# A hybrid sparse-attention and convolution layer on eight cores: narrower first chunks, column-split first panels, two result buffers, and eight x tiles transposed by DMA

## The chip, the cores and the metric

One Trainium2 chip, eight cores. Every core runs the same program on its own data: cores 2b and 2b+1 share batch b, each computing 1024 of its 2048 positions. The cores exchange nothing. The metric is device microseconds of the slowest core for one execution.

## The reference

The layer normalises x, projects it to 19,504 columns, and feeds two mixers whose outputs are gated and merged:

```
hn   = rmsnorm(x, norm_g)                       # x: (4, 2048, 2048) float32
proj = hn @ w_in + b_in                         # w_in: (2048, 19504)
q, kc, vc, ks, vs, kw, vw, g_nsa, z_attn, u, c_c, c_b, z_conv, g_merge = split(proj)
kcb, vcb = compress_blocks(kc), compress_blocks(vc)        # 127 blocks of 32 positions, small MLP
o_cmp, p_cmp = compressed_attention(q, kcb, vcb)
idx   = select_blocks(p_cmp)                    # the best 8 of 32 blocks of 64 keys, per query
o_sel = selected_attention(q, ks, vs, idx)
o_win = window_attention(q, kw, vw)             # last 512 keys
o_attn = sum of the three, gated by sigmoid(g_nsa)
y_attn = (o_attn * silu(z_attn)) @ p_attn
y_conv = (short_conv(u, c_b, c_c) * silu(z_conv)) @ p_conv
y   = sigmoid(g_merge)[0] * y_attn + sigmoid(g_merge)[1] * y_conv
out = rmsnorm(x + y @ w_o, final_g)
```

There are 16 query heads of 128 in 4 groups, each group with one key and value head.

## The kernel before, in words

**Data.** `x` comes in 16 tiles of 128 positions x 2048 channels (1 MiB each). After normalisation each tile is wanted with channels on the partitions: own positions go to `hown`, the others to `hctx`, both parts of the tensor `hT`. `order` (L303) says which position block is the tt-th tile. Weights come in panels of 256 columns, 16 row blocks of 128 (2 MiB in float32). The first four panels, the columns of `kc` (panels 0, 1) and `vc` (panels 2, 3), are fetched by SP as float32 in two halves of eight row blocks each (`staged`, L1214) and turned to bf16 by ScalarE (`cast`, L653); all later ones are fetched and converted by GpSimd's queue (`load`, L1149). Stage 0 and 2 use the same space, which is also where the last context tiles go; `staged(2, half)` therefore waits for a cast of panel 0.

**First stage.** For each x tile: SP loads it (`tile`, L1209; from the fifth tile on it waits until the tile four before has been normalised), ScalarE takes the sum of squares and the root (`stat_ops`, L641), VectorE takes the reciprocal and scales the row (`normed`, L829), TensorE transposes it in 16 blocks of 128x128 into PSUM (`transposes`, L402), and VectorE multiplies by the gain into `hT` (`gained`, L838, two halves of eight blocks). VectorE runs these in one order by hand: `normed(tt + 1)` ahead of `gained(tt)`, except for tiles in `GATED`, where it comes after. TensorE starts with 80 matmuls of the identity on itself (`keep_busy`, L500), then does transposes of four tiles with 24 more such matmuls behind each.

Then come the chunks of `kc` and `vc`. A chunk is one weight column block of 128 against up to 512 positions: 16 matmuls that add up over the row blocks. `X_ORDER` (L52) lists pairs of panel and position range, two chunks each (36 chunks in all); `X_SPAN` gives for each range its first slot, its width and how many tiles must be there. `later` (L509) says behind which chunk the transposes of which tile are issued. ScalarE's order is also by hand: `stat_before` and `cast_before` (L705, L707) say ahead of which chunk's result copy (`by_phase`, L685) it takes which tile's statistics and which cast. Chunk results rotate over four PSUM banks, so a chunk waits for the copy four chunks before it.

**Attention.** After the compression MLP and group 0's q, key and value chunks, 32 units follow (`u` = 8 x group + query tile), each with 4 to 21 items: one item is the scores of 128 keys, an exponential, a mask or cut, and the values matmuls. Between the items TensorE works off chunks of the next group (`fill`), spread by `fill_plan` with the weights 2.0, 2.0, 1.5 for the first three units of a group. VectorE's program is one list over the items (L1051 on). For a unit with `selects(u)` (query tiles 2 to 7 of a group) `chain(u)` computes the block selection; it is eleven small steps, run either spread over five items (`chain_step`) or, where this unit or the next does not select, all at once. Its result `selbT` goes through DRAM and back to become `keep` (`kept`, L1241, on SP: four small DMAs, a wait, two more), which `mask` (L994) needs from the unit's seventh item on. At the end of a unit `finish(u, 1)` writes the result to `obf`, and SP's transposing DMA (`turned`, L1236) moves it into `oT`. The next unit's write of `obf` waits for that DMA (L982).

**The rest** is the other projections, the convolution, the output matmul and the last normalisation.

```
            for tt in range(16):
                gated = tt + 1 in GATED
                if tt + 1 < 16 and not gated:
                    normed(tt + 1)
                gained(tt)
                if gated:
                    normed(tt + 1)
```

## Time and profile before

| What | us |
|---|---|
| Median of the 3 runs shown | 2041.87 |
| Lowest and highest of them | 1864.79, 2135.76 |
| The profiled execution's own time | 1863.55 |
| Its span, slowest core (core 0) | 1862.0 |
| Span of the other seven cores | 1857.2 to 1861.0 |
| TensorE busy in the span | 1834.0 |

The span runs from the first to the last instruction of a core; 1.55 us of the execution's own time lie around it. "Busy" is the time in which an engine has an instruction in work. TensorE's matmuls overlap, so its busy time says that it had work, not how fast it went.

### The profile page before, as it was taken

To read this page: it belongs to the slowest core of one execution; us is meant where nothing else is said; L and a number is where in the kernel's file an instruction comes from. 1 tells how busy PE (TensorE), PEld (TensorE's weight loads), DVE (VectorE), ACT (ScalarE), POOL (GpSimd) and SP (SyncE) were. 2 spreads that over 40 slices of the span, in tenths; PEclk is the share of its full clock that TensorE was granted. 3 is DMA by queue.
4 is the path that set the end of the run, shared out by engine and by line. 5 is a ranking of instruction groups with operands and counts; after the bars stand their busy time and mean duration, and the time that the engine had idled before them with its cause. 6 is when DMAs were issued, how large, how long until landed. Compare 5 with 4: busy or idle time off the path is not lost.

```text
span 1862.0 us, 32634 instructions; the slowest of 8 cores (1857.2 to 1862.0 us)
## 1 busy us (share of the span) xinstructions
PE 1834.0 (98%) x11869; PEld 1056.5 (57%) x11914; DVE 622.9 (33%) x1625; ACT 562.7 (30%) x925; POOL 190.9 (10%) x332
## 2 busy tenths in 40 slices
PE   7999999999999999999999999999999999999998
PEld 5654475675675676654455555555444444444787
DVE  3720024564554556661113333133111111101235
ACT  5711226656656654642220011110111100011013
POOL 0001011111111111210001000000000000000100
PEclk9999999999999999999999999999999999999999
DMA  9807424214214223345434434434434434334944
GB/s 308 256 13 106 68 34 76 49 35 76 56 37 74 50 40 64 79 86 92 89 69 73 86 68 76 83 69 73 86 68 79 80 68 86 73 71 106 251 94 159
DMA packets 66890, 163.40 MB, mean 88 GB/s; under 512 B 29232, under 2 KB 32816, under 8 KB 62768
## 3 DMA queue, kind: packets, MB, share of 16 engines
q0 software_dynamic: 31456, 105.35, 32.5%
q1 hardware_dynamic: 35280, 55.97, 9.9%
q8 instruction: 100, 1.64, 0.4%
q14 instruction: 54, 0.44, 0.1%
HBM read 253.85 MB, written 8.59 MB: 141 GB/s over the span
## 4 chain that ended last, share of the span: by engine, by line
PE 95%; DVE 2%; DMA 1%; issue 1%; ACT 0%; DVEq 0%; SPq 0%; ACTq 0%
PE psum L400 95%; DMA sb_R<-sb_obf 1%; PE psum L411 1%; DMA sb_R<-xctx 1%; DVE sb_hT L846 1%; DVE sb_obf L985 0%; DVE sb_hT L1110 0%; ACT sb_R L645 0%; DVE sb_sm L972 0%; DVE sb_hT L1120 0%; ACT sb_KV L816 0%; DVE sb_oc L985 0%; ACT sb_oc L731 0%; DVE sb_KV L894 0%; DVE sb_KV L1047 0%
## 5 line engine op out<-in xcount | busy, mean ns | idle before, releaser
L400 PE MATMUL psum<-sb_hT,sb_pan 128*128 128x512 bf16 (+3 forms) x4126 | 874.4, 361 | 6.0 <-DVE sb_hT L846 2.5
L400 PEld LDWEIGHTS psum<-sb_hT,sb_pan 128*128 128x128 bf16 x4160 | 405.8, 98 | 386.2 <-issue 10.7
L400 PE MATMUL psum<-sb_hT,sb_KV 128*128 128x512 bf16 (+2 forms) x2045 | 408.1, 360 | 0.7 <-DVE sb_hT L846 0.5
L400 PE MATMUL psum<-sb_R,sb_KV 128*128 128x512 bf16 (+1 forms) x1320 | 318.7, 349 | 2.4 <-ACT sb_oc L731 1.2
L400 PEld LDWEIGHTS psum<-sb_hT,sb_KV 128*128 128x128 bf16 x2048 | 199.8, 98 | 201.9 <-issue 2.3
L666 ACT ACTIVATE sb_KV<-psum,sb_cA 128x512 f32<-128x512 f32 (+2 forms) x144 | 92.3, 641 | 689.1 <-PE psum L400 689.0
L752 ACT ACTIVATE sb_pT<-psum 128x512 bf16<-128x512 f32 x392 | 234.0, 597 | 202.0 <-PE psum L400 199.3
L400 PE MATMUL psum<-sb_KV,sb_pT 128*128 128x129 bf16 x1728 | 169.1, 221 | 0.4
L400 PEld LDWEIGHTS psum<-sb_R,sb_KV 128*128 128x128 bf16 x1328 | 130.1, 98 | 69.1 <-issue 3.3
L1098 DVE TENSOR_TENSOR sb_KV<-psum,sb_KV 128x512 f32<-128x512 f32 x64 | 44.3, 692 | 373.1 <-PE psum L400 373.1
L400 PEld LDWEIGHTS psum<-sb_KV,sb_pT 128*128 128x128 bf16 x1728 | 131.9, 98 | 64.4 <-issue 2.0
L400 PE MATMUL psum<-sb_pan,sb_hT 128*128 128x256 bf16 (+1 forms) x1152 | 136.7, 263 | 0.5 <-DVE sb_gsig L900 0.5
L1001 DVE TENSOR_TENSOR sb_pT<-sb_pT,sb_keep 128x512 bf16<-128x512 bf16 x240 | 101.1, 422 | 88.8 <-ACT sb_pT L752 69.0
L1163 POOL DMA_DIRECT2D sb_pan<-wpan x120 | 63.9, 537 | 622.1 <-PE psum L400 622.1
L400 PEld LDWEIGHTS psum<-sb_pan,sb_hT 128*128 128x128 bf16 x1152 | 103.2, 98 | 25.0 <-issue 0.5
L1171 POOL TENSOR_SCALAR_AFFINE_SELECT sb_pT<-sb_pT 128x512 bf16<-128x512 bf16 x88 | 58.4, 664 | 343.9 <-ACT sb_pT L752 343.9
L1163 POOL DMA_DIRECT2D sb_KV<-wpan x74 | 41.0, 558 | 450.3 <-PE psum L400 447.7
L1011 DVE SCALAR_TENSOR_TENSOR sb_KV<-psum,sb_cA,sb_KV 128x390 f32<-128x390 f32 (+1 forms) x48 | 27.6, 577 | 123.7 <-PE psum L400 123.2
L894 DVE TENSOR_TENSOR sb_KV<-psum,sb_bv 128x256 bf16<-128x256 f32 x64 | 27.0, 421 | 83.6 <-PE psum L400 83.6
L1022 DVE TENSOR_TENSOR sb_hT<-sb_KV 128x512 bf16<-128x512 f32 x32 | 22.2, 692 | 92.9 <-ACT sb_KV L666 92.9
L803 ACT ACTIVATE sb_KV<-sb_hT 128x1024 f32<-128x1024 f32 x14 | 14.8, 1057 | 113.0 <-DVE sb_hT L1120 112.4
L1120 DVE TENSOR_TENSOR sb_hT<-psum,sb_hT 128x256 f32<-128x256 f32 x64 | 26.2, 423 | 63.0 <-PE psum L400 52.1
(108 smaller groups left out, 987.5 us busy)
## 6 DMA issues: line engine op xcount, KB each, us to landing
sb_pan<-wpan POOLq DMA_DIRECT2D x120, 512.0 KB, 8.2
sb_KV<-wpan POOLq DMA_DIRECT2D x74, 512.0 KB, 8.2
sb_R<-xctx SPq DMA_DIRECT2D x8, 1024.0 KB, 10.1
sb_KV<-xctx SPq DMA_DIRECT2D x8, 1024.0 KB, 11.1
sb_hT<-xctx SPq DMA_DIRECT2D x8, 1024.0 KB, 21.9
out<-sb_hT SPq DMA_DIRECT2D x14, 512.0 KB, 2.7
sb_hT<-wpan SPq DMA_DIRECT2D x6, 1024.0 KB, 15.5
sb_R<-wpan POOLq DMA_DIRECT2D x6, 512.0 KB, 31.0
```

The source lines that it names most:

```text
L400: return pe.matmul(out, lhsT=lhsT, rhs=rhs, start=start, stop=stop, skip_group_check=True)
L411: t = pe.transpose(out=pv[:, k8 * 128:(k8 + 1) * 128], in_=xn[tt % 2][:, kc * 128:(kc + 1) * 128], identity=ident[:])
L666: return act.activation(out=out, in_=psb[c.bank][:, 0:c.n], func=func, bias=bias)
L752: act.activation(out=pT[it % 3][:], in_=psb[n % 2][:, 0:512], func=AF.Exp, scale=SCALE).then_inc(s_sa, 1)
L894: dve.tensor_tensor(out=vals[:, c.ci, :, c.tile, 0:128], in0=psb[c.bank][:, 0:256].rearrange("p (w d) -> p w d", w=2), in1=bvv[:, c.ci, :, :],
L1001: dve.tensor_tensor(out=p, in0=p, in1=keep[:, u % 2, kt, :].unsqueeze(1).to_broadcast([128, 4, 128]), op=ALU.min).then_inc(s_msk, 1)
L1011: dve.scalar_tensor_tensor(out=sl, in0=psb[c.bank][:, 0:c.n], scalar=bias_col("cc", c.tile), in1=sl, op0=ALU.add, op1=ALU.mult).then_inc(s ...
L1022: dve.tensor_tensor(out=ycT[:, c.tile, c.t0:c.t0 + 512], in0=yt[:, c.t0:c.t0 + 512], in1=zs[c.ci], op=ALU.mult).then_inc(s_cv, 1)
L1098: dve.tensor_tensor(out=sl, in0=psb[c.bank][:, 0:c.n], in1=sl, op=ALU.mult).then_inc(s_ed, 1)
L1120: dve.tensor_tensor(out=sl, in0=psb[c.bank][:, 0:256], in1=sl, op=ALU.add).then_inc(s_ed, 1)
L1163: pool.dma_start(out=pan[p.slot][:, half * 8:half * 8 + 8, 0:v.shape[2]], in_=v[:, half * 8:half * 8 + 8, :]).then_inc(d_pan[p.slot], 16)
L1171: pool.affine_select(out=p, in_=p, pattern=[[0, 4], [1 if lo else -1, 128]], compare_op=ALU.is_ge, fill=0.0, base=0 if lo else -1, channel ...
```

## The change

Six things. (1) The first panels are laid out by halves of columns: a staged half is 128 columns of all 16 row blocks, and the cast writes it so; a chunk waits for its own column half. SP fetches panel 0 ahead of tile 3, and both halves of panel 3 ahead of tile 5. (2) The first chunks cover three tiles (384 columns) and tiles 3, 4 and 5 get chunks of 128 columns; there are 52 chunks in place of 36. Three tiles are transposed ahead of the first chunk in place of four, with 24, 24 and 40 identity matmuls behind them; `GATED` and ScalarE's lists change. (3) Tiles 8 to 15 are not transposed by TensorE: SP issues a transposing DMA of 128x2048 from `xn` into the second half of `hctx`, and `gained` reads from there; tiles 8 to 11 are now the own positions, tiles 12 to 15 the others, which are scaled in place. (4) `obf` becomes two buffers by parity of the unit; the identity and `peT` live in the second one until it is used. (5) Ahead of a unit that selects, the chain is always spread over items; before, it ran at once for query tile 2 of a group. (6) The wait for the last value tile moves from ahead of the item loop into the first item's values.

```diff
@@ -48,11 +48,12 @@
-GATED = (4, 6)
-X_ORDER = tuple((pi, ci) for ci, pis in ((0, (0, 1, 2, 3)), (5, (0, 1)), (1, (2, 3)), (7, (0, 1)), (2, (0, 1, 2, 3)), (3, (0, 1, 2, 3)))
-                for pi in pis)
-X_SPAN = {0: (0, 512, 4), 1: (0, 512, 8), 2: (4, 512, 12), 3: (4, 512, 16), 5: (0, 256, 6), 7: (2, 256, 8)}
+GATED = (3, 4, 5)
+X_ORDER = ((0, 4), (1, 4), (0, 6), (1, 6), (2, 0), (3, 0)) + tuple((pi, ci) for ci in (5, 7, 9, 3, 2) for pi in range(4))
+X_SPAN = {0: (0, 512, 4), 2: (4, 512, 16), 3: (4, 512, 12), 4: (0, 384, 3), 5: (0, 128, 5), 6: (3, 128, 4), 7: (1, 128, 6),
+          9: (2, 256, 8)}
+TURNED = range(8, 16)
@@ -211,9 +212,7 @@
-        ident = T("ident", [128, 128], BF16)
-        peT = T("peT", [128, 64], BF16)
@@ -224,7 +223,8 @@
-        obf = T("obf", [128, 512], BF16)
+        obf = [T("obf%d" % i, [128, 512], BF16) for i in range(2)]
+        ident, peT = obf[1][:, 0:128], obf[1][:, 128:192]
@@ -293,18 +293,27 @@
-        s_msk, d_sel, d_turn = sem("s_msk"), sem("d_sel"), sem("d_turn")
+        s_msk, d_sel = sem("s_msk"), sem("d_sel")
+        d_turn = [sem("d_turn%d" % i) for i in range(2)]
-        order = [8 * a + 2 * c + b for a in range(2) for b in range(2) for c in range(4)]
+        d_xt = [sem("d_xt%d" % i) for i in range(2)]
+        order = [8 * a + 2 * c + b for a in range(2) for b in ((0, 1), (1, 0))[a] for c in range(4)]
+        def tile_home(tt):
+            pos = order[tt]
+            return hown[:, :, pos // 2, 2:130] if pos % 2 else hctx[:, pos // 8, :, pos // 2 % 4, :]
+        def turned_to(tt):
+            return hctx[:, 1, :, tt % 4, :]
...
@@ -444,9 +453,9 @@
+                    if c.panel < FIRST_PANELS and i - first[c.panel] < 2:
+                        pe.wait_ge(s_cast, 2 * c.panel + c.tile % 2 + 1)
                 for kc in range(lo, hi):
-                    if c.panel < FIRST_PANELS and first[c.panel] == i and kc % 8 == 0:
-                        pe.wait_ge(s_cast, 2 * c.panel + kc // 8 + 1)
@@ -468,7 +477,7 @@
                 lo = index[seg, 0, 0]
-                pe.wait_ge(s_ea, ea_at[index["kc" if seg == "w1k" else "vc", 3, 3]])
+                pe.wait_ge(s_ea, ea_at[index["kc" if seg == "w1k" else "vc", 3, 2]])
@@ -499,19 +508,21 @@
-                    mm(psb[0][:, 0:128], ident[:], ident[:], True, True)
+                    mm(psb[0][:, 0:128], ident, ident, True, True)
             keep_busy(80)
-            for tt in range(4):
+            for tt in range(3):
                 transposes(tt)
-                keep_busy(24)
-            later = {5: (4,), 6: (5,), 8: (6,), 10: (7,), 12: (8,), 13: (9,), 14: (10,), 15: (11,), 17: (12,), 19: (13,), 21: (14,), 23: (15,)}
+                keep_busy((24, 24, 40)[tt])
+            later = {1: (3,), 9: (4,), 13: (5,), 16: (6,), 19: (7,), 23: (8,), 26: (9,), 28: (10,), 30: (11,), 36: (12,), 37: (13,),
+                     38: (14,), 39: (15,)}
                 for tt in later.get(n, ()):
-                    transposes(tt)
+                    if tt not in TURNED:
+                        transposes(tt)
@@ -573,6 +584,8 @@
                     pe.wait_ge(s_sa, sa_at["item", it])
+                if it == 0:
+                    pe.wait_ge(s_ed, ed_at[index["vv", 15, 0]])
@@ -596,7 +609,6 @@
             pe.wait_ge(s_halo, 2)
-            pe.wait_ge(s_ed, ed_at[index["vv", 15, 0]])
             for it, (u, j) in enumerate(items):
@@ -652,10 +664,11 @@
                 act.wait_ge(d_half[k] if half == 0 else d_rest[k], 16)
-                act.activation(out=pan[panels[k].slot][:, 8 * half:8 * half + 8, :], in_=stage[k][:, 8 * half:8 * half + 8, :],
+                to = pan[panels[k].slot][:, :, 128 * half:128 * half + 128].rearrange("p (k two) n -> p k two n", two=2)
+                act.activation(out=to, in_=stage[k][:, 8 * half:8 * half + 8, :].rearrange("p k (two n) -> p k two n", two=2),
                                func=AF.Identity).then_inc(s_cast, 1)
-            for tt in range(4):
+            for tt in range(3):
                 stat_ops(tt)
@@ -702,9 +715,9 @@
-            stat_before = {3: (4,), 5: (5,), 6: (6,), 7: (7,), 8: (8,), 9: (9,), 10: (10,), 11: (11,), 12: (12,), 13: (13,),
-                           14: (14,), 15: (15,)}
-            cast_before = {0: ((1, 0), (1, 1)), 1: ((2, 0),), 2: ((2, 1),), 4: ((3, 0),), 5: ((3, 1),)}
+            stat_before = {0: (3,), 8: (4,), 10: (5,), 11: (6,), 14: (7,), 17: (8,), 20: (9,), 23: (10,), 26: (11,), 29: (12,),
+                           31: (13,), 33: (14,), 35: (15,)}
+            cast_before = {1: ((1, 0),), 2: ((1, 1),), 3: ((2, 0),), 5: ((2, 1),), 9: ((3, 0),), 10: ((3, 1),)}
@@ -829,7 +842,9 @@
                 dve.reciprocal(out=stat[:, 32 + tt:33 + tt], in_=stat[:, 16 + tt:17 + tt]).then_inc(s_rstd, 1)
-                if tt >= 2:
+                if tt - 2 in TURNED:
+                    dve.wait_ge(d_xt[tt % 2], 16 * (TURNED.index(tt - 2) // 2 + 1))
+                elif tt >= 2:
                     dve.wait_ge(s_tr, 2 * (tt - 1))
@@ -838,14 +853,16 @@
                     j = 2 * tt + half
-                    dve.wait_ge(s_tr, j + 1)
-                    pos = order[tt]
-                    to = hown[:, :, pos // 2, 2:130] if pos % 2 else hctx[:, pos // 8, :, pos // 2 % 4, :]
-                    if half == 0 and tt in (8, 12):
-                        dve.wait_ge(s_cast, 6 if tt == 8 else 8)
+                    if tt in TURNED:
+                        dve.wait_ge(d_xt[tt % 2], 16 * (TURNED.index(tt) // 2 + 1))
+                    else:
+                        dve.wait_ge(s_tr, j + 1)
+                    to = tile_home(tt)[:, half * 8:half * 8 + 8, :]
+                    if half == 0 and tt == 8:
+                        dve.wait_ge(s_cast, 8)
                     dve.tensor_tensor(
-                        out=to[:, half * 8:half * 8 + 8, :],
-                        in0=psb[4 + j % 4][:].bitcast(BF16).rearrange("p (k t) -> p k t", k=8),
+                        out=to, in0=turned_to(tt)[:, half * 8:half * 8 + 8, :] if tt in TURNED
+                        else psb[4 + j % 4][:].bitcast(BF16).rearrange("p (k t) -> p k t", k=8),
                         in1=cA[:, CA_NG + half * 8:CA_NG + half * 8 + 8].unsqueeze(2).to_broadcast([128, 8, 128]),
@@ -978,12 +995,12 @@
                         dve.wait_ge(s_fw, FN * (u + 1))
-                        if u:
-                            dve.wait_ge(d_turn, 16 * u)
+                        if u >= 2:
+                            dve.wait_ge(d_turn[par], 16 * (u // 2))
                 for h in (2 * k - 2, 2 * k - 1):
                     dve.scalar_tensor_tensor(
-                        out=acc if br == 2 else obf[:, h * 128:(h + 1) * 128],
+                        out=acc if br == 2 else obf[par][:, h * 128:(h + 1) * 128],
                         in0=psb[ob + h // 2][:, (h % 2) * 129:(h % 2) * 129 + 128], scalar=gr[:, h:h + 1], in1=acc,
@@ -1053,7 +1070,7 @@
                 for k in range(5):
-                    if selects(u) and selects(u + 1) and cmp_values_at(u, j - 1 - k):
+                    if selects(u + 1) and cmp_values_at(u, j - 1 - k):
                         chain_step(u + 1, k)
@@ -1067,7 +1084,7 @@
                             conv_step(chunks[i].tile, 0)
-                if cmp_values_at(u, j) and not (selects(u) and selects(u + 1)):
+                if cmp_values_at(u, j) and not selects(u + 1):
                     chain(u + 1)
@@ -1078,7 +1095,8 @@
                 if n == 0:
-                    dve.wait_ge(d_turn, 16 * 32)
+                    dve.wait_ge(d_turn[0], 16 * 16)
+                    dve.wait_ge(d_turn[1], 16 * 16)
...
@@ -1153,7 +1171,7 @@
-                    pool.dma_start(out=peT[:], in_=cAd[:, CA_PEK:CA_PEK + 64]).then_inc(d_pe, 16)
+                    pool.dma_start(out=peT, in_=cAd[:, CA_PEK:CA_PEK + 64]).then_inc(d_pe, 16)
@@ -1218,25 +1236,40 @@
+            def turned_tile(tt):
+                if tt == 8:
+                    sp.wait_ge(s_cast, 8)
+                elif tt - 4 in TURNED:
+                    sp.wait_ge(s_hn, 2 * (tt - 4) + 2)
+                sp.wait_ge(s_xn, tt + 1)
+                sp.dma_start_transpose(out=turned_to(tt), in_=xn[tt % 2]).then_inc(d_xt[tt % 2], 16)
             tile(0)
             sp.dma_start(out=cA[:], in_=cAd).then_inc(d_cA, 16)
-            for tt in range(1, 4):
+            for tt in range(1, 3):
                 tile(tt)
-            for k in range(3):
+            staged(0, 0)
+            staged(0, 1)
+            tile(3)
+            for k in range(1, 3):
                 staged(k, 0)
             staged(3, 0)
+            staged(3, 1)
             tile(5)
-            staged(3, 1)
             for tt in range(6, 16):
                 tile(tt)
+                if tt - 4 in TURNED:
+                    turned_tile(tt - 4)
+            for tt in range(max(TURNED[0], 12), 16):
+                turned_tile(tt)
             sp.dma_start(out=bv[:], in_=bvd).then_inc(d_bv, 16)
                 sp.wait_ge(s_fs, FN * (u + 1))
-                sp.dma_start_transpose(out=oT[:, 4 * g:4 * g + 4, qt * 128:(qt + 1) * 128], in_=obf[:]).then_inc(d_turn, 16)
+                sp.dma_start_transpose(out=oT[:, 4 * g:4 * g + 4, qt * 128:(qt + 1) * 128], in_=obf[u % 2][:]).then_inc(d_turn[u % 2], 16)
@@ -1348,6 +1381,8 @@
+    for k in range(FIRST_PANELS):
+        laid[k] = laid[k].reshape(128, 16, 2, 128).transpose(0, 2, 1, 3).reshape(128, 4096)
```

The diff is cut: the lines that only rename `ident[:]` to `ident` are left out.

## Rows read from the trace of the kernel before

**Rows 1.** The page: busy time by engine
```profile
PE 1834.0 (98%) x11869; PEld 1056.5 (57%) x11914; DVE 622.9 (33%) x1625; ACT 562.7 (30%) x925; POOL 190.9 (10%) x332
```

**Rows 2.** Windows, TensorE: window, length, busy (instructions), granted clock, DMA share, GB/s
```profile
0.00:20.00 20.00, 12.21 (x162) 1.00 0.87 270
20.00:30.00 10.00, 6.14 (x84) 0.90 1.00 343
...
60.00:80.00 20.00, 19.47 (x171) 1.00 0.82 246
...
100.00:120.00 20.00, 19.89 (x116) 1.00 0.00 1
```

**Rows 3.** Timeline, 17 to 29 us: start, us, engine, line, op [idle before]
```profile
19.55 2.35 DVE L846 TENSOR_TENSOR sb_hT<-psum,sb_cA 128x1024 bf16<-128x1024 bf16 x2
...
22.09 1.29 DVE L835 TENSOR_SCALAR sb_R<-sb_KV,sb_stat 128x2048 bf16<-128x2048 f32 x1
23.29 4.61 DVE L846 TENSOR_TENSOR sb_hT<-psum,sb_cA 128x1024 bf16<-128x1024 bf16 x4
...
24.71 1.91 ACT L655 ACTIVATE sb_pan<-sb_hT 128x2048 bf16<-128x2048 f32 x1 [0.96 <-DMA sb_hT<-wpan]
...
28.54 1.06 PE L400 MATMUL psum<-sb_hT,sb_pan 128*128 128x512 bf16 x2 [2.51 <-DVE sb_hT L846]
```

**Rows 4.** The chain that ended last, 76 to 92 us: start, us, what
```profile
78.64 3.45 PE psum L400 x16
82.09 0.89 PE psum L411 x16
...
87.33 3.49 PE psum L400 x32
```

**Rows 5.** Line 690, ScalarE's copies of the first chunks: ns min/median/max, first and last
```profile
L690 ACT ACTIVATE sb_KV<-psum,sb_cA x36: 456/687/689, 33.5 to 153.2; 128x512 bf16<-128x512 f32 x28, 128x256 bf16<-128x256 f32 x8
```

**Rows 6.** Timeline, ScalarE, tile 5's statistics and the cast behind them
```profile
49.02 1.90 ACT L645 ACTIVATE sb_R<-sb_R 128x2048 bf16<-128x2048 f32 x1
...
51.21 1.89 ACT L655 ACTIVATE sb_KV<-sb_hT 128x2048 bf16<-128x2048 f32 x1
```

**Rows 7.** Windows of 2 us, TensorE, columns as in rows 2
```profile
28.00:30.00 2.00, 1.46 (x4) 0.50 1.04 365
...
40.00:42.00 2.00, 1.91 (x9) 0.82 1.10 358
```

**Rows 8.** Tile sb_obf, its transposing DMAs: ns of the issue; time to landing
```profile
L1239 SPq DMA_TRANSPOSE sb_R<-sb_obf x32: 1190/1216/2304, 283.9 to 834.9; - x32
...
DMA to landing us min/median/max: 2.4/2.6/8.6
```

**Rows 9.** DMA queues from 282 to 288 us, one such transfer among them
```profile
q1 hardware_dynamic: 544, 0.13, 10.8%
```

**Rows 10.** Waits of TensorE, whole span: us in total, times, longest
```profile
PE psum L400 <- DVE sb_KV L1011: 2.0, 1, 2.0
...
PE psum L400 <- ACT sb_oc L731: 1.2, 2, 0.8
PE psum L400 <- DVE sb_KV L894: 0.8, 1, 0.8
```

**Rows 11.** Timeline, first group: the selection, its DMAs and its first use
```profile
290.43 0.21 DVE L946 STREAM_TRANSPOSE sb_selbT<-sb_selb 128x32 bf16<-128x32 bf16 x1
...
294.10 1.08 POOL L1163 DMA_DIRECT2D sb_pan<-wpan  x2
...
295.16 2.35 SPq L1253 DMA_DIRECT2D sb_keep<-sel  x2
...
305.90 0.43 DVE L1001 TENSOR_TENSOR sb_pT<-sb_pT,sb_keep 128x512 bf16<-128x512 bf16 x1 [2.63 <-DMA sb_keep<-sel]
...
306.48 0.39 PE L400 MATMUL psum<-sb_KV,sb_pT 128*128 128x129 bf16 x4
```

**Rows 12.** Waits of VectorE, 270 to 760 us: us in total, times, longest
```profile
DVE sb_pT L1001 <- DMA sb_keep<-sel: 5.3, 4, 2.6
```

More of the change, by code:

```diff
@@ L411, in transposes @@
                         t = pe.transpose(out=pv[:, k8 * 128:(k8 + 1) * 128], in_=xn[tt % 2][:, kc * 128:(kc + 1) * 128],
-                                         identity=ident[:])
+                                         identity=ident)
                     t.then_inc(s_tr, 1)
@@ L1143, in pool_program @@
         def pool_program(pool):
-            pool.memset(ident[:], 1.0).then_inc(s_id, 1)
+            pool.memset(ident, 1.0).then_inc(s_id, 1)
             pool.wait_ge(s_id, 1)
-            pool.affine_select(out=ident[:], in_=ident[:], pattern=[[1, 128]], compare_op=ALU.is_equal, fill=0.0,
+            pool.affine_select(out=ident, in_=ident, pattern=[[1, 128]], compare_op=ALU.is_equal, fill=0.0,
                                base=0, channel_multiplier=-1).then_inc(s_id, 1)
```

## The prediction

> **What bounds the kernel now.** I read the page first: TensorE is busy 1834.0 of the 1862.0 us [rows 1]. So only two things can pay: TensorE's own instructions, and the 28 us in which it has none. The windows say where those lie [rows 2]: 7.8 us in the first 20 and 3.9 in the next 10, then about 0.5 in each of the following 20 us at most. The rest is the tail and a few waits among the attention items, of which the list of TensorE's waits has 4.0 us [rows 10]. The timeline of the start shows why TensorE begins late: its first data matmul is at 28.54, behind the gain step of the fourth tile [rows 3]. From there it has work without a break until the last first-stage chunk, whose copy starts at 153.2 [rows 5]. The change is in this stretch and at the borders of the attention groups.
>
> I check the stretch by its own prices, all from the chain's rows [rows 4]: 16 matmuls of 512 columns take 3.45 us, a tile's 16 transposes 0.89, and 32 matmuls of 256 columns 3.49, so 1.75 a chunk; a chunk of 384 columns, three quarters of the first, is 2.6. 28 chunks of 3.45, 8 of 1.75 and 12 tiles of 0.89 are 121.3; with the start at 28.54, 1.7 lost to half the clock at the first chunk and about 1.1 at the clock of 0.81 from 40 us [rows 7], and 0.5 of idle between 60 and 80 us [rows 2], that is 153.1. The measured end is 153.2, so the prices hold.
>
> **Start.** VectorE runs the gain of tile 1 until 21.9, then the scaling of tile 3 (1.29), then the gain of tiles 2 and 3 (4.61) [rows 3]. With tile 3 gated, the gain of tile 2 follows at once: 21.9 + 2.35 = 24.25; the same 0.6 from gain to first matmul gives 24.9. Is the weight there? ScalarE waits for panel 0's second half until 24.71, with tile 3 ahead of it [rows 3]. At the 343 GB/s of this window [rows 2] one MiB takes 3.1 us, so counted back from that 24.71 the half before it came at 21.6 and tile 3 at 18.6. SP now puts panel 0 ahead of tile 3: its halves land at about 18.6 and 21.6 and are cast by 20.5 and 23.5. Gain: 3.7 us. Ends: 0 if the first chunk meets another wait, 3.7 + 1.7 if the half clock also goes (40 identity matmuls shorten the gap ahead of the first chunk from 2.5 to some 1.7 us). I take 3.7, as the clock of 0.50 came after a gap and nothing shows that 1.7 us is short enough.
>
> **Transposes removed.** Eight tiles of 0.89 leave TensorE: 7.1 us. Of these none was hidden, as TensorE was never idle there. But tile 3's now lie behind the first data chunk where they were ahead of it before: 0.89 comes back. Net 6.2.
>
> **Narrower chunks.** The columns are the same. Twenty chunks have 128 columns. The nearest row is the transposes, also 16 of 128: 0.89, where a quarter of 3.45 is 0.86. So 20 x 0.03 = 0.6 more. The lower end is 0; the upper, should a weight load of 98 ns not hide behind a 56 ns matmul, would be 20 x 16 x 0.042 = 13; but the transposes load a new block each too and keep 56 ns, so I keep 0.6 and leave the upper end out.
>
> **ScalarE as the cover.** It copies 16 more chunks. Between 456 ns for 256 columns and 687 for 512 [rows 5] a 128-column copy is about 0.34 by the slope, 0.46 at most. From the first chunk of tile 4 to the last of tile 5, TensorE needs 16 x 0.89 + 3 x 0.89 = 16.9 us; ScalarE needs 16 x 0.34 and five tiles' statistics at 2.2 [rows 6] (from its start to the start of the next work), 16.4 (18.4 at 0.46). Four banks of slack hide it: 0, upper end 1.5. One order costs: ahead of the eleventh copy it takes tile 5's statistics and only then casts panel 3's second half. Before, its statistics began at 49.0 with one half panel fewer ahead of it in the queue [rows 6]; ScalarE came from other work then, so it had landed in the 3 us before, and one transfer of 3.1 more makes 49 to 52. I take 50.5; with statistics 2.2 and cast 1.9 that is 54.7. By the chunks' prices TensorE gets there at 24.9 + 1.7 + 2 x 2.6 + .89 + 2 x 2.6 + 4 x .89 + 3 x 3.45 + .89 = 52.7. I charge 2.0 (ends 0 and 3.5).
>
> **The transposing DMAs.** The trace has none of this size. One of 128x512 takes 1.2 to issue and 2.6 to landing at the median, 8.6 at most, with a panel load in the queues [rows 8]; its 544 packets held 10.8% of the 16 engines for 6 us, 0.65 us if spread over all [rows 9]. Four times the size: 2.6 - 0.65 + 4 x 0.65 = 4.6 at best, 4 x 2.6 = 10.4 at worst. I take 5.5, near the low end, since the queue is empty after 76 us [rows 2] and only an x tile of 3 us stands ahead of the first ones. Now the chain. TensorE ends the twelfth chunk at 54.7 + 3.45 = 58.2, the short ones at 58.2 + 16.9 = 75.1, those of 256 at 75.1 + 8 x 1.75 = 89.1, and eight more of 512 at 116.7: at 89.1 it wants tile 11 and at 116.7 tile 15. Tile 8's statistics stand ahead of the eighteenth copy, at some 64.4, and tile 9's ahead of the twenty-first, at 68; with 2.2 and 1.3 they are scaled at 68 and 72. Each round of one parity is a landing T, gain 2.35, scaling 1.3 and issue 0.4: tile 11 is issued at 76.3 + T and in place at 79 + 2T, tile 15 at 87 + 4T. At T = 5.5 that is 90 and 109: a stall of 0.9, say 1.0. The gain step reads SBUF instead of PSUM at the price of before, as its gain operand is float32 in both; it isn't on the path. At T = 10.4: 99.8 and 128.6, stalls of 10.7 and 1.2. Behind SP's transposes wait only the x tiles 13 to 15, paced by the same chain, and `bv`, wanted far later.
>
> The VectorE page of the Trainium skill (VectorE: DVE Perf Modes, "The three transpose paths" and "Rules for kernel authors") speaks against this part: TensorE for a 128x128 transpose where PSUM will do, 1309 ns for one by DMA. An estimate from it, 16 blocks one after the other, is 21 us a tile. The row says 2.6 for four blocks, half of what that sum gives, so blocks overlap at least in part.
>
> **Head in sum.** -3.7 - 6.2 + 0.6 + 2.0 + 1.0 - 0.5 (the idle of 60 to 80 us, where the gain step was late) = -6.8.
>
> **Two result buffers.** VectorE waited three times for the transposing DMA; TensorE felt it as 1.2 us behind the copy of `oc` [rows 10]. It goes: -1.2. The next use of the same buffer is now two units later; 31 units take 551 us [rows 8], so 36 us on average against 8.6 for the slowest landing, and nothing comes in its place.
>
> **The moved wait.** TensorE's 0.8 behind the last value tile [rows 10] is now covered by two score matmuls and the first filling piece: -0.8. The 2.0 behind the convolution at 727 us has another cause and stays.
>
> **The spread chain.** This is the part that costs. In the first group `selbT` was ready at 290.6, at once after the compressed values. Spread, steps 1 to 3 stand behind `finish` of the window branch, which takes 2.1 us and waits for the fourth item: ready about 2.8 later. And that path has no slack: `keep` landed just before 305.90, VectorE had waited 2.63 for it, and TensorE used the result at 306.48 with no idle to speak of [rows 11]. The small DMAs, issued later, also meet the panel load issued at 294.10 [rows 11]. On the other hand the landing at 305.9 may be set by that load's traffic, which ends when it did before. Between 0 and 2.8 a group, four groups: 0 to 11.2. I take 2.0, since of four waits for `keep` this one has 2.6 of the 5.3 us [rows 12]: only the first group's mask clearly lies on the edge.
>
> **Sum.** -6.8 - 1.2 - 0.8 + 2.0 = -6.8. Against the profiled execution, 1863.55 - 6.8 = **1856.8 us**. I predict at the level of that execution, whose rows carry the sum and whose time the lowest run (1864.79) repeats; the median of the three shown is 9.6% above it, and nothing in the rows holds that difference. A measurement of this kernel tells about 2% (37 us) from no change.
>
> **Rivals.** (A) The late selection takes all of 2.8 in each group: -8.8 + 11.2 = +2.4, 1866. For it: at 306.48 there is no slack. Against: the other three waits for `keep` have 2.7 us together [rows 12], and each may have slack behind it. (B) The slower side: the transposing DMA scales with its blocks, T = 10.4, and TensorE stalls 11.9 rather than 1.0 at the chunks of tiles 8 to 15: -6.8 + 10.9 = +4.1, 1867.7. It decides from T = 9 on, where the stall 2T - 10.1 eats the other 7.8. For large T tile 15 sets it, 4T - 29.7: over 2% slower needs 45 us of stall, T of 18.7, and four times the slowest landing, 34, would be +100. For it: the landing of 8.6 and the size; against: 0.65 us of engine time. The Trainium skill's figure (same page and section) would give T = 21, a stall of 54 and 1910 us. (C) The change doesn't do what it says: the start is set by the transfers (DMA share 1.00 from 20 to 30 us [rows 2]), ScalarE and the casts, and what TensorE gains early it gives back waiting for tiles: the transposes' 6.2 less 3 to 6 of stalls, and nothing at the start: 1860 to 1863.
>
> **How the numbers follow.** Forecast 0.60, A 0.12, B 0.13 with a further 0.03 beyond T = 18.7, C 0.12. The low end: no stalls (-3), no half clock (-1.7), no cost of the chain (-2): 1850. The high end holds A and B: 1869. Over 2% slower only the slow end of B, 0.04 with mishaps; over 2% faster needs 37 us where the idle and the transposes together are 35: 0.01. The rest, 0.95, is within 2%.
>
> **What would show it.** Right: first data matmul near 24.9; 128 transposes in place of 256; last first-stage copy near 146.5; transposes landing in 5 to 6 us; no wait for `obf` in VectorE's list; at each group's third unit a wait for `keep` of some us longer. Wrong: transposes of 10 us and TensorE waiting for the gain step near 90 us; a first chunk that still waits; `keep` stalls of over 2 us on TensorE in all groups.

## The result, and the profile after

The changed kernel takes 1876.25 us (median of six runs, 1874.99 to 1897.49); the kernel before took 1865.53 beside it. The ratio is 1.0083, 95% interval 1.0062 to 1.0104: 0.8% slower, where 0.4% faster was forecast, and 7 us above the top of the range. By the bound of 2% it is no change; the interval is narrow enough to say that it is slower. The profiled execution is the one of 1897.49, in which cores 4 to 7 had a lower granted clock (0.974 to 0.988 on the mean, the others 0.991 to 0.994), so what follows is read on core 0, whose span is 1871.0 us (1862.0 before).

The page of the changed kernel answers to [rows 1]: TensorE is as full as before, with more busy time rather than less (this row is of core 4).

```profile
PE 1863.5 (98%) x12034; PEld 1073.1 (57%) x12034; DVE 623.7 (33%) x1625; ACT 566.6 (30%) x941; POOL 192.7 (10%) x332
```

ScalarE's copies of the first chunks answer to [rows 5]. The last one starts at 163.0, where 153.2 was before and 146.5 was predicted. What follows it takes 1708.0 us (1708.8 before), so on core 0 the whole loss is in the first stage. That is not so on every core: read in the same way, the time behind the last copy is 5.6, 2.2 and 4.1 us longer than before on cores 1, 2 and 3. Experiments 5 and 10 take that part up.

```profile
L703 ACT ACTIVATE sb_KV<-psum,sb_cA x52: 348/468/689, 28.3 to 163.0; 128x128 bf16<-128x128 f32 x20, 128x512 bf16<-128x512 f32 x20, 128x256 bf16<-128x256 f32 x8, 128x384 bf16<-128x384 f32 x4
```

TensorE's waits (total us, times, longest) answer to [rows 10]:

```profile
PE psum L409 <- DVE sb_hT L863: 14.0, 2, 12.7
...
PE psum L409 <- ACT sb_KV L668: 4.3, 1, 4.3
...
PE psum L409 <- DVE sb_pT L1018: 1.8, 3, 0.9
PE psum L409 <- DVE sb_KV L1028: 1.7, 1, 1.7
```

The 0.8 for `vv` and the 1.2 for `oc` of before are gone. New are 12.7 us for the gain step (L863), 4.3 for a cast (L668) and three short waits for the selection mask (L1018). The timeline of core 0 says where the first two are, and when the first data matmul runs:

```profile
25.25 5.36 PE L409 MATMUL psum<-sb_hT,sb_pan 128*128 128x384 bf16 x32 [1.24 <-DVE sb_hT L863]
...
51.88 1.91 ACT L657 ACTIVATE sb_R<-sb_R 128x2048 bf16<-128x2048 f32 x1 [3.36 <-DMA sb_R<-xctx]
...
54.08 1.89 ACT L668 ACTIVATE sb_KV<-sb_hT 128x2048 bf16<-128x2048 f32 x1
...
56.12 6.12 PE L409 MATMUL psum<-sb_hT,sb_KV 128*128 128x512 bf16 x16 [4.30 <-ACT sb_KV L668]
...
105.94 6.41 PE L409 MATMUL psum<-sb_hT,sb_pan 128*128 128x512 bf16 x22 [12.75 <-DVE sb_hT L863]
```

First data matmul 25.25, predicted 24.9. ScalarE waited 3.36 us for x tile 5 with panel 3's half uncast behind it in its list, and TensorE waited for that cast. The last line is the chunk that needs tile 11. The chain that ended last says what made it late:

```profile
72.70 5.93 SPq L1245
...
78.73 0.51 SPq L1230
...
79.34 6.94 SPq L1245
...
87.00 6.74 SPq L1245
...
94.45 8.78 DMA sb_hT<-sb_R
...
104.46 1.23 DVE sb_hT L863
...
105.94 19.14 PE psum L409 x81
```

L1245 is the transposing DMA, L1230 an x tile. From 72.7 to 94.5 the path is SP itself: each transposing DMA, issued right behind an x tile of 1 MiB, holds SP for 6 to 7 us, the next pair cannot be issued until then, and the fourth (tile 11) goes out at 94.45, where the prediction's chain has 76.3 + 5.5 = 81.8. A second path ends only hundredths of a microsecond earlier. An x tile also waits until the tile four before it has been scaled, and that waits for a landing and a gain step. Tile 11's scaling ended at 93.71, where SP came free at 93.74:

```profile
92.43 1.28 DVE L850 TENSOR_SCALAR sb_R<-sb_KV,sb_stat 128x2048 bf16<-128x2048 f32 x1
```

On core 2 this scaling came last (90.78 against 89.52), so neither path may be called the only one. The row of L1245 gives all eight transfers: the first four held SP for 5.9 to 6.9 us and landed 8.8 to 10.5 us after issue, the last four landed after 4.3 to 5.0, with no x tile in the queue.

```profile
L1245 SPq DMA_TRANSPOSE sb_hT<-sb_R x8: 1792/4452/6942, 72.7 to 115.5; - x8
...
DMA to landing us min/median/max: 4.3/6.9/10.5
```

The DMA view of 72 to 104 us shows the 16 engines full in this stretch (queue: packets, MB, share of the 16 engines; then median us to landing):

```profile
q1 hardware_dynamic: 10491, 7.03, 109.0%
...
sb_R<-xctx SPq DMA_DIRECT2D x2, 1024.0 KB, 7.1
sb_KV<-xctx SPq DMA_DIRECT2D x2, 1024.0 KB, 7.2
sb_hT<-sb_R SPq DMA_TRANSPOSE x5, 8.8
```

Experiment 4 shows that such a hold comes without an x tile in SP's own queue, when the engines are full.

Windows of 2 us show a second cost behind the wait (window, length, busy, granted clock, DMA share, GB/s):

```profile
106.00:108.00 2.00, 2.00 (x5) 0.50 0.00 0
108.00:110.00 2.00, 2.00 (x8) 0.75 0.88 167
110.00:112.00 2.00, 2.00 (x11) 1.00 0.51 95
```

After 12.7 us without work TensorE is granted 1.2 GHz and gets 2.4 back some 3 us later, which costs 1.5 us in these windows. The same stands behind the 4.3 us for the cast, where it costs 2.6:

```profile
56.00:58.00 2.00, 1.88 (x5) 0.50 0.97 324
58.00:60.00 2.00, 2.00 (x6) 0.50 1.01 287
60.00:62.00 2.00, 2.00 (x8) 0.69 0.99 301
```

Such windows give a budget on core 0, from 24 us to the last first-stage copy: idle is the length less the busy time, and clock loss is busy time times (1 - granted clock). The last column is the end less these two, so it holds the first 24 us as well.

| | end, us | idle | clock loss | rest |
|---|---|---|---|---|
| before | 153.2 | 3.4 | 2.6 | 147.2 |
| after | 163.0 | 18.7 | 4.1 | 140.2 |

The rest shrank by 7.0 us. About 2.0 of that stood in the window from 24 to 26 us of before: the end of tile 3's transposes and 24 identity matmuls, ahead of the first data matmul.

```profile
24.00:26.00 2.00, 2.00 (x37) 1.00 1.06 336
```

The other 5.0 answer to the predicted 7.1 - 0.89 - 0.6 = 5.6. The stalls grew by 15.3 and the clock loss by 1.5.

### The profile page after: what moved, and what is told of

Same layout as the page of the kernel before. It is cut to its first block, busy times and chain, and to the rows that moved or that the text cites. A ratio compares the mean times of both kernels' runs of the same rounds, so it can differ in the third digit from the quotient of the medians.

```text
span 1896.0 us, 32979 instructions; the slowest of 8 cores (1868.3 to 1896.0 us)
## 1 busy us (share of the span) xinstructions
PE 1863.5 (98%) x12034; PEld 1073.1 (57%) x12034; DVE 623.7 (33%) x1625; ACT 566.6 (30%) x941; POOL 192.7 (10%) x332
## 4 chain that ended last, share of the span: by engine, by line
PE 90%; DMA 4%; DVE 2%; issue 1%; SPq 1%; ACT 0%; POOL 0%; DVEq 0%; ACTq 0%; POOLq 0%
PE psum L409 90%; DMA sel<-sb_selbT 2%; DMA sb_hT<-sb_R 1%; DMA sb_keep<-sel 1%; DMA sb_R<-xctx 1%; SPq L1282 1%; DVE sb_hT L863 1%; SPq L1245 0%; DVE sb_oc L1002 0%; PE psum L420 0%; DVE sb_KV L1064 0%; DVE sb_R L850 0%; SPq L1230 0%; SPq L1286 0%; DVE sb_hT L1128 0%
## 5 line engine op out<-in xcount | busy, mean ns | idle before, releaser
L409 PE MATMUL psum<-sb_hT,sb_pan 128*128 128x512 bf16 (+5 forms) x4288 | 894.8, 360 | 11.7 <-DVE sb_hT L863 8.6
L409 PEld LDWEIGHTS psum<-sb_hT,sb_pan 128*128 128x128 bf16 x4288 | 416.3, 99 | 400.0 <-issue 49.7
L409 PE MATMUL psum<-sb_hT,sb_KV 128*128 128x512 bf16 (+4 forms) x2176 | 419.9, 355 | 0.0
L409 PEld LDWEIGHTS psum<-sb_hT,sb_KV 128*128 128x128 bf16 x2176 | 211.1, 99 | 202.8 <-issue 28.8
L1018 DVE TENSOR_TENSOR sb_pT<-sb_pT,sb_keep 128x512 bf16<-128x512 bf16 x240 | 101.3, 422 | 93.1 <-ACT sb_pT L765 66.4
L703 ACT ACTIVATE sb_KV<-psum,sb_cA 128x128 bf16<-128x128 f32 (+3 forms) x52 | 26.8, 520 | 77.8 <-PE psum L409 77.7
## 6 DMA issues: line engine op xcount, KB each, us to landing
sb_KV<-xctx SPq DMA_DIRECT2D x8, 1024.0 KB, 10.2
```

Of the source, the lines that this page charges most:

```text
L409: return pe.matmul(out, lhsT=lhsT, rhs=rhs, start=start, stop=stop, skip_group_check=True)
L703: act.activation(out=by_n[:, :, c.t0:c.t0 + c.n // 128, c.ci % 2, :], in_=psb[c.bank][:, 0:c.n].rearrange("p (s n r) -> p r s n", n=8, r=1 ...
L1018: dve.tensor_tensor(out=p, in0=p, in1=keep[:, u % 2, kt, :].unsqueeze(1).to_broadcast([128, 4, 128]), op=ALU.min).then_inc(s_msk, 1)
```

## The experiments

Three theories after the result. First, the transposing DMA is slow only beside x tiles in SP's queue, and costs TensorE the 12.7 us and the clock behind it. Second, ScalarE's order costs more than the 2.0 charged. Third, the spread chain costs more than 2.0 and was covered by the gains of the result buffers. Rivals: a transposing DMA of this size is slow by itself (rival B), and the chain costs nothing. The expectations call the kernels by the short names in brackets, and their letters are names of theories that each of them explains. All ratios are to the kernel before, timed in the same rounds; where two experiments are compared by their ratios, the difference is uncertain by 0.15 to 0.2%.

**1 (e1). No tile by DMA.**

```diff
-TURNED = range(8, 16)
+TURNED = ()
...
-            for tt in range(max(TURNED[0], 12), 16):
-                turned_tile(tt)
```

> The changed kernel with all 16 tiles transposed by TensorE, at the places that its own table gives; everything else as changed. Theory S (SP holds each 128x2048 transpose 5 to 7 us and so serialises transposes and x tiles): the 12.7 us wait for the gain step near 95 us and the half clock of 13.7 us behind it (worth about 6.8) go, 8 x 0.89 = 7.1 us of transposes come back; the last first-stage copy starts near 150.5 instead of 163.0 on core 0 and the time is about 1875.5 - 12.5 = 1863. Rival L (the wait comes from the late x tiles or ScalarE's order, not from the transposing DMA): the wait stays at 8 us or more, the time is 1878 or above.

1867.45 us, ratio 1.0018 (1.0008 to 1.0028). The wait for tile 11 is gone; core 0's first stage ends at 155.0 instead of 163.0 (150.5 was expected), though TensorE has 128 transposes more. So the eight DMA transposes cost the changed kernel some 0.65%, 12 us. It remains slower than before, so they are not all of it: the budget has 5.7 idle and 1.5 clock loss, 3.9 of the idle being the same cast.

**2 (e2). Only the last four tiles by DMA**: those issued when no x tile is left to load.

```diff
-TURNED = range(8, 16)
+TURNED = range(12, 16)
```

> The changed kernel with only tiles 12 to 15 transposed by DMA, tiles 8 to 11 by TensorE. Theory S: SP's transposes of these four take some 24 us from about 90 us on, the last one is wanted at about 122, so TensorE waits for nothing there and has 3.6 us less to do than in e1: last first-stage copy near 147, time about 1859 to 1860. Rival P (any transposing DMA of this size, wherever it stands, delays the stage): within 1 us of e1 or slower than it.

1864.15 us, ratio 1.0002 (0.9992 to 1.0012): less was won than the 1859 to 1860 expected. The first stage ends at 151.0 on core 0 (147 expected), with 5.1 us of waiting for the cast in it. SP's timeline, the tile's row, and the DMA view of 92 to 105 us, in which three of the transfers and nearly nothing else run:

```profile
86.50 15.73 SPq L1245 DMA_TRANSPOSE sb_hT<-sb_R  x4
```

```profile
L1245 SPq DMA_TRANSPOSE sb_hT<-sb_R x4: 1694/1932/2989, 86.5 to 100.5; - x4
...
DMA to landing us min/median/max: 4.4/4.4/6.0
```

```profile
q1 hardware_dynamic: 6021, 1.52, 62.4%
```

A 128x2048 transposing DMA by itself lands after 4.4 us. It moves 2048 packets and 0.52 MB, so 6021 packets are 2.9 of them, and 62.4% of 13 us is 8.1: 2.8 us of the 16 engines each. The prediction's low bound was 4.6 with 2.6 of engine time, so the scaling by blocks from [rows 8, 9] was right; rival B as it was reasoned (the size alone makes it 10.4) is wrong. The VectorE page of the Trainium skill (VectorE: DVE Perf Modes, "The three transpose paths") gives 1309 ns per 128x128 block by DMA; 16 blocks in 4.4 us are 0.28 us each, so for transfers in a row of this size the measurement decides against adding that figure up.

**3 (e3). TensorE kept busy through the wait for tile 11**, with 220 identity matmuls into a bank that nothing reads, ahead of chunk 36.

```diff
+                if n == 36:
+                    for _ in range(220):
+                        mm(psb[7][:, 0:128], ident, ident, True, True)
```

> The changed kernel with 220 matmuls of the identity on itself (into a free bank, 12.3 us) ahead of the chunk that waits for tile 11. They add nothing to the result and lie in the wait. If the half clock behind the wait is a cost of its own (theory C), the granted clock stays 1.00 after the wait and the chunks behind it take 3.45 us from the first on: the last first-stage copy comes 5 to 7 us earlier than 163.0 on core 0 and the time is about 1870. If the half clock came from something else, the time stays at 1875 or goes up.

1875.16 us, ratio 1.0055 (1.0037 to 1.0073). The granted clock never falls in the wait or behind it:

```profile
104.00:106.00 2.00, 2.00 (x19) 1.00 0.00 0
106.00:108.00 2.00, 2.00 (x11) 1.00 0.82 156
```

Core 0's stage ends at 159.9 (changed kernel: 163.0), 3.1 us earlier where 5 to 7 were expected. Not all of that is clock. Tile 11's gain step was done by 103.8 here and at 105.7 there, and the first data matmul behind the wait starts at 104.43 instead of 105.94. From that matmul to the last copy it is 55.5 us instead of 57.1: 1.6 us, the 1.5 that the windows of the changed kernel give. The rest of the low clock there lies inside the wait, where TensorE has nothing to do and loses nothing by it. The intervals of the two ratios overlap, so the time itself settles nothing.

**4 (e4). The x tiles 12 to 15 fetched by GpSimd's queue**, so that SP issues only transposes.

```diff
-                tile(tt)
+                if tt < 12:
+                    tile(tt)
...
+                    for tt in range(12, 16):
+                        pool.wait_ge(s_xn, tt - 3)
+                        pool.dma_start(out=xb[tt % 4], in_=xctx[order[tt] * 128:(order[tt] + 1) * 128, :]).then_inc(d_xg[tt % 4], 16)
```

> The changed kernel with the x tiles 12 to 15 fetched by GpSimd's queue in place of SP's. If the x tiles behind SP's transposes are what makes TensorE wait (rival L), the wait for tile 11 falls from 12.7 to 5 us or less and the time to about 1866. If the rounds of scaling, transposing and gain are (theory S), tile 13's transposes no longer stand behind a load but each still takes SP 5 to 7 us: the wait falls by 1 to 3 us, the time is 1872 to 1875.

1901.63 us, ratio 1.0200 (1.0178 to 1.0222): both expectations missed. The wait for tile 11 doubled to 25.2. The tile's row and the DMA view of 66 to 98 us:

```profile
L1252 SPq DMA_TRANSPOSE sb_hT<-sb_R x8: 1692/2904/22900, 68.6 to 136.5; - x8
...
DMA to landing us min/median/max: 4.3/10.5/28.3
```

```profile
q1 hardware_dynamic: 4322, 2.29, 59.0%
q0 software_dynamic: 533, 2.12, 51.1%
...
sb_R<-xctx POOLq DMA_DIRECT2D x2, 1024.0 KB, 23.2
sb_hT<-sb_R SPq DMA_TRANSPOSE x2, 28.0
```

SP's queue was not a bottleneck that a second queue could open. SP, which here has only transposes to issue in this stretch, is held for up to 22.9 us by one of them, so the hold does not need an x tile in its own queue; the first theory was too narrow in this. Both kinds got slower: 28.0 us for a transpose that takes 4.4 alone, 23.2 for an x tile. The engines are full (110% together) while they move 4.4 MB in 32 us, half of the 8.6 MB that the 270 GB/s of [rows 2] would give. The Trainium skill says that the queue from which a DMA is issued saves only the issuer's time, since all run on the same 16 engines and interleave (DMA: Bandwidth & Descriptors, "Issuing engines are not separate DMA queues"). That no time was won agrees; that both kinds took three times as long as from one queue (8.8 and 7.1 in the view of the changed kernel) is this run's.

**5 (e5). Experiment 2 with the chain at once for query tile 2, as before the change.**

```diff
-                    if selects(u + 1) and cmp_values_at(u, j - 1 - k):
+                    if selects(u) and selects(u + 1) and cmp_values_at(u, j - 1 - k):
...
-                if cmp_values_at(u, j) and not selects(u + 1):
+                if cmp_values_at(u, j) and not (selects(u) and selects(u + 1)):
```

> e2 with the chain of each group's third unit run at once again, as in the kernel before. Theory K (the spread chain makes the selection late): TensorE's wait for the masked scores (1.6 us on core 0, 0.5 to 2.5 elsewhere) goes to 0.3 or less, VectorE's longest wait for the selection's transfer falls, and the ratio to the kernel before goes from e2's 1.0002 to about 0.9990. Rival N (the waits come from panel loads beside the small DMAs and would be there anyway): TensorE's wait stays at 1 us or more, ratio 1.000 +- 0.0005.

1858.27 us, ratio 0.9974 (0.9963 to 0.9984): 0.28% below experiment 2, more than expected (0.9990). TensorE's waits for the mask, 0.5 to 2.9 us on the eight cores of experiment 2, are 0.3 us at most.

**6 (e6). Experiment 2 with the cast ahead of tile 5's statistics** (one copy later for these).

```diff
-            stat_before = {0: (3,), 8: (4,), 10: (5,), 11: (6,), 14: (7,), ...
+            stat_before = {0: (3,), 8: (4,), 11: (5, 6), 14: (7,), ...
```

> e2 with one order of ScalarE changed: the second half of panel 3 is cast ahead of tile 5's statistics, which move behind it. Theory O (that order is what holds TensorE at 52 us, 3.6 to 5.1 us, and brings the half clock near 55 us, worth up to 1.7 or 3.4): the wait falls under 0.5 us, no clock of 0.5 near 55 us, the last first-stage copy comes 4 to 7 us earlier (144 to 147 on core 0), ratio about 0.9970. Rival D (the transfers are late themselves: half panel 3 or tile 5 lands too late): the wait only moves, to the half panel or to tile 5's gain step, 2 us or more remain, ratio 0.999 or above.

1859.22 us, ratio 0.9978 (0.9968 to 0.9988), 0.24% below experiment 2; the 0.9970 expected is within the interval. The first stage ends at 144.1 to 145.7 on the eight cores (148.2 to 152.0 in experiment 2). The window that had no TensorE work is full, at full clock:

```profile
54.00:56.00 2.00, 2.00 (x17) 1.00 1.03 283
```

**7 (e8). Both edits, last four tiles by DMA.**

> e2 with both edits of e5 and e6. If both theories hold and add up: ratio 0.996 to 0.9965, some 1857 where the kernel before takes 1863.8; if the gains overlap or the transfers bind, 0.998 or above.

1852.79 us, ratio 0.9946 (0.9931 to 0.9961). It beats both kernels and its ratio is below the 0.9960 to 0.9965 expected, though the interval just reaches them. The budget of core 0 to 145.6: 2.1 idle, no clock loss, 143.5 rest. Its waits of TensorE have only what every version has at the start, 1.2 for a transposed tile, and the convolution's:

```profile
PE psum L409 <- DVE sb_KV L1028: 1.5, 1, 1.5
PE psum L409 <- DVE sb_hT L863: 1.2, 1, 1.2
PE psum L409 <- ACT sb_pan L668: 0.9, 1, 0.9
```

**8 (e9). The late part alone**: the kernel before with two result buffers and the moved wait.

```diff
-        obf = T("obf", [128, 512], BF16)
+        obf = [T("obf%d" % i, [128, 512], BF16) for i in range(2)]
...
+                if it == 0:
+                    pe.wait_ge(s_ed, ed_at[index["vv", 15, 0]])
...
-            pe.wait_ge(s_ed, ed_at[index["vv", 15, 0]])
```

> The kernel before with only the two result buffers (the identity and peT in the second) and the moved wait for the last value tile; first stage, transposes and chain as before. By my sum: VectorE waits no more for the result buffer (8.8 us before), TensorE's 1.2 us behind the copy and 0.8 behind the last value tile go: ratio 0.9989. Rival: the time is handed on to the next wait (the convolution at 727 us, panel loads): ratio 0.9997 to 1.0003.

1863.20 us, ratio 0.9997 (0.9987 to 1.0007). The two waits of [rows 10] are gone from the list, yet the time can't be told from no change; 2.0 us were predicted, and the interval allows from 2.4 less to 1.3 more.

**9 (e7). Both edits, no tile by DMA.**

> e8 (cast first, chain at once) with all tiles transposed by TensorE. The four transposes that come back are 4 x 0.89 = 3.6 us and nothing waits for the DMA in e8: ratio to the kernel before 0.9965 where e8 has 0.9946. If the DMA's transposes in e8 cost something elsewhere, the ratio is 0.9955 or less.

1859.55 us, ratio 0.9974 (0.9963 to 0.9985). 0.9965 was expected. Against experiment 7 the four DMA transposes are worth 0.28%, 5 us, where four tiles' transposes of 0.89 are 3.6. So a transposing DMA pays where nothing else is in the queue.

**10 (e11). The spread chain alone**, on the kernel before.

```diff
-                    if selects(u) and selects(u + 1) and cmp_values_at(u, j - 1 - k):
+                    if selects(u + 1) and cmp_values_at(u, j - 1 - k):
...
-                if cmp_values_at(u, j) and not (selects(u) and selects(u + 1)):
+                if cmp_values_at(u, j) and not selects(u + 1):
```

> The kernel before with the chain of each group's third unit spread over items, and nothing else. Theory K: TensorE waits 1.5 to 4 us for the masked scores, in some cores a clock of 0.5 for 3.4 us near 725 us follows, ratio 1.0015 to 1.003. Rival: with one result buffer other waits cover it: 1.0000 +- 0.0007.

1870.06 us, ratio 1.0029 (1.0018 to 1.0041): 5.4 us by itself (the profiled cores span 1860.8 to 1865.8, where before they span 1857.2 to 1862.0; core 0 alone would not show it). In the first group SP's timeline answers to [rows 11], and over the groups VectorE's waits answer to [rows 12]:

```profile
293.11 2.54 SPq L1249 DMA_DIRECT2D sel<-sb_selbT  x4
301.12 1.17 SPq L1253 DMA_DIRECT2D sb_keep<-sel  x2
```

```profile
DVE sb_pT L1001 <- DMA sb_keep<-sel: 10.5, 5, 3.7
```

VectorE's first use in that group, and TensorE's waits for the mask over the whole span (none on core 0 before):

```profile
304.56 0.42 DVE L1001 TENSOR_TENSOR sb_pT<-sb_pT,sb_keep 128x512 bf16<-128x512 bf16 x1 [1.62 <-DMA sb_keep<-sel]
```

```profile
PE psum L400 <- DVE sb_pT L1001: 2.2, 3, 1.1
```

The result is 2.4 us later (292.8, was 290.43), near the 2.8 that the prediction had; and its way back starts 6.0 us later (301.12, was 295.16), as the four small DMAs now go out at 293.1, just ahead of a panel load (294.27), and land during it. Yet this costs core 0 nothing in the first group: the two DMAs back now land in 2.7 us instead of 10.2, as most of the load is through, the mask is used at 304.56 instead of 305.90, and TensorE does not wait there. Its three waits on core 0 are 1.1, 0.8 and 0.3 us near 430, 600 and 725 us, in the later groups; cores 1, 4 and 7 wait in the first group too (2.1, 1.9 and 1.4) and 3.0 to 3.6 us in all. These waits are less than the 5.4 us of the times; where the others go is open.

**11 (e12). Both edits, eight tiles by DMA**: the change as it was, with its other two faults mended.

> The changed kernel with cast first and chain at once, tiles 8 to 15 by DMA as changed. What TensorE gains at 52 us (4.3 and the half clock there) it should give back waiting for tile 11, which SP's transposes set: last first-stage copy 161 to 163 on core 0 as in the changed kernel, so only the chain's 4 to 5 us are won: ratio 1.0055 to 1.006, against e8's 0.9946. Rival: the first two gains add up as in e8 and the ratio is 1.0035 or less.

1872.04 us, ratio 1.0043 (1.0026 to 1.0060), lower than the 1.0055 to 1.0060 expected, above the rival's 1.0035. The first stage still ends at 163.9: with the cast's stall gone, TensorE is at tile 11 sooner and waits 15.4 us instead of 12.7. The 5 us won at 55 us were given back at 100, so in the changed kernel the DMA path alone set the end of the stage. Against experiment 7 (four tiles instead of eight) it costs 0.97%, 18 us.

**12 (e13). Experiment 7 with a second load of the same x tile ahead of each of its four transposes.** It leaves out nothing and adds 4 MiB of loads; ScalarE and VectorE wait for these only at the stage's end (those lines are not shown).

```diff
...
+                sp.dma_start(out=xb[tt % 4], in_=xctx[order[tt] * 128:(order[tt] + 1) * 128, :]).then_inc(d_re, 16)
                 sp.dma_start_transpose(out=turned_to(tt), in_=xn[tt % 2]).then_inc(d_xt[tt % 2], 16)
```

> e8 with SP fetching the same x tile (1 MiB) once more ahead of each of the four transposing DMAs, into space that is free then; the result doesn't change. It measures one transposing DMA of 128x2048 with a plain 1 MiB transfer in the same queue. Without: 4.4 us to landing, SP held 1.7 to 3.0. If the two only add up: 4.4 + 3.1 = 7.5, SP held 3 or less beyond the load. If they hinder each other (theory M): 9 us or more and SP held 5 to 7, as for tiles 8 to 11 of the changed kernel.

One execution was timed, 1856.82 us. SP's timeline, and the landing of the four transposes:

```profile
82.75 7.09 SPq L1249 DMA_TRANSPOSE sb_hT<-sb_R  x1
89.95 0.52 SPq L1248 DMA_DIRECT2D sb_R<-xctx  x1
90.51 6.94 SPq L1249 DMA_TRANSPOSE sb_hT<-sb_R  x1
```

```profile
L1249 SPq DMA_TRANSPOSE sb_hT<-sb_R x4: 6481/6826/7095, 82.7 to 105.3; - x4
...
DMA to landing us min/median/max: 8.6/9.7/10.6
```

The same four transfers that take 1.7 to 3.0 us of SP and 4.4 us to land in experiment 2 take 6.5 to 7.1 and 9.7 with an x tile ahead of each. This is the pair's price with nothing but such pairs in the queue, and the one of the changed kernel. It seems to cost little here (1856.82 against 1852.79, but one execution and no ratio); that these tiles are wanted last would explain it, and was not tested.

## Why the prediction was wrong

**What failed: the DMA-transposed tiles.** The prediction charged 1.0 us for "a landing T, gain 2.35, scaling 1.3 and issue 0.4" per round with T = 5.5. Two terms were mis-sized. T is 4.4 alone (experiment 2) but 9.7 with an x tile of 1 MiB ahead of it (experiment 12), as tile 8's took from its issue at 72.70 to its gain step at 82.41. And "issue 0.4" is 6 to 7 us of SP, which the row of before couldn't show since no large transfer stood ahead of its DMA. The formula itself was near: with T = 9.7 its stall is 2T - 10.1 = 9.3, so T is the larger part, and the rest of the measured 12.7 is SP: tile 9 was scaled at 75.86 and its transpose went out at 79.34, 3.4 us later, behind tile 8's. (The prediction has it at about 72.4. The other 3.5 are lateness of TensorE's transposes before it, and this put off TensorE's own arrival at tile 11 by 4.1, so the two nearly cancel.) The step that failed is the sentence "the queue is empty after 76 us" [rows 2]. It was misread: between the last two windows shown in [rows 2], the kernel before has traffic until about 90 us, two more x tiles and `bv`.

```profile
86.00:88.00 2.00, 2.00 (x27) 1.00 0.97 231
```

And the added 2.8 us of engine time per tile fills the gaps that there are. Both engine times were at hand, 3.1 for an x tile and 2.6 for a transpose. Four pairs at 5.7 from 72.7 on put tile 11 at 95.5 at the earliest, without its gain step, and TensorE was there at 93.2 (105.94 - 12.75); the prediction wanted it at 89.1. Measured, a pair took 7.2.

Rival B had the place, the point from which it decides (T = 9) and nearly the T (10.4), though its time, 4.1 us more than before, is not half of the 10.7 measured. Its reason, the number of blocks, was wrong, so its T is near by luck; the company in the queue does it.

**The clock behind a stall** stands in no term of the sum. It was 1.5 us at tile 11 (the windows from 106 to 110 us; 1.6 in experiment 3) and 2.6 at the cast (those from 56 to 62 us).

**ScalarE's order**: the stall was found and predicted at 2.0, its kind right, its size 4.3, since x tile 5 landed at 51.9 and not 50.5 and TensorE was there at 51.8, not 52.7. With the clock it was 5 us (experiment 6, 0.24%). In the changed kernel itself it cost nothing in the end (experiment 11).

**The spread chain**: direction right, size 5.4 instead of 2.0 (experiments 5 and 10 agree). It was named "the part that costs"; the value was taken near the low end because "only the first group's mask clearly lies on the edge". That reason failed: on core 0 the first group cost nothing and the later ones did, and on other cores both did (experiment 10). One core's four rows were too few for it.

**Right**: the start (24.9; 25.25, and the half clock behind it went too, which I hadn't taken), the transposes' 6.2 less the narrow chunks' 0.6 (5.0 of 5.6 by the budget; four chunks of 128 columns start 3.57 us ahead of the next ones, 0.89 each, as taken), ScalarE's 128-column copies (0.36, predicted 0.34), the gain step's price from SBUF (1.22 us a half as before), no wait for `obf`. The -2.0 of the result buffers and the moved wait is not resolved.

**The account of the head**: predicted to end at 146.5, measured 163.0, 16.5 apart. Idle beyond the 3.0 charged for both stalls: 14.0. Clock behind them 4.1, less 2.6 kept from before that went: 1.5. The start 0.4. Left, not attributed: 0.6, which is what the budget misses of the 5.6.

What stays open: why a pair of x tile and transpose takes 7.2 us of full engines where the two alone sum to 5.9 (3.1 + 2.8), why it is far worse from two queues, and what the spread chain costs beyond TensorE's waits for the mask.

## What to carry to other kernels

Price a DMA in the company that it will have: add the engine time of all that shares the 16 engines in a round, set it against the time in which the consumer uses up a round, and count what it holds of the engine that issues it. "The queue is idle there" holds only for the kernel whose trace says so.

A stall of TensorE costs its length and some us at half the clock behind it. A latency chain may be spread only where its end has slack, in every group and on every core: one core's first group told nothing of the others here. Before one stall is mended, ask if the next sets the end: experiment 11 gave back all that experiment 6 had won.

## What the runs showed of the hardware

A transposing DMA of 128x2048 (bf16, SBUF to SBUF) uses 2.8 us of the 16 engines and lands in 4.4 us alone, in 9.7 behind a 1 MiB load in its own queue, and in 28.0 beside loads of another queue; the loads slow down with it, to 23.2. And while the engines are full an issue can hold SP for 7 us, in experiment 4 for 22.9; alone it took 1.7 to 3.0. A stall of 12.7 us was followed by some 3 us at half the clock, one of 4.3 by some 5.
